# Second products of a dense-computed expert FFN: the order of the two splits on ScalarE and VectorE

**Profile.** One profiled execution on the slowest core, in us unless ns is written; L12 is line 12 of the kernel. 1 busy time (PEld: TensorE's weight loads), 2 busy tenths in 40 slices (PEclk: granted clock), 3 DMA queues, 4 the chain that ended last, 5 costly groups with the idle time before them and its releaser, 6 DMA issues.

```text
span 1991.6 us, 30160 instructions
## 1 busy us (share of the span) xinstructions
PE 1882.2 (95%) x11211; PEld 1688.2 (85%) x11211; DVE 1380.1 (69%) x2885; ACT 836.0 (42%) x1429; POOL 608.5 (31%) x639
## 2 busy tenths in 40 slices
PE   7989988888986999999999999999999999999999
PEld 7866666666654878899999999999999999999999
DVE  5454564554643654389898779999677787878777
ACT  4335434444453543242433456666433333333332
POOL 4024032032141100058888721121222222222221
PEclk9989999999987999999999999999999999999999
DMA  3210211211202642259999978998789999999996
GB/s 120 97 59 31 72 43 50 68 38 55 80 11 94 210 130 81 90 177 344 328 329 325 310 233 327 341 342 300 264 302 320 317 319 320 323 317 322 321 314 235
DMA packets 150961, 416.12 MB, mean 209 GB/s; under 512 B 16000, under 2 KB 64288, under 8 KB 148768
## 3 DMA queue, kind: packets, MB, share of 16 engines
q1 hardware_dynamic: 110784, 269.31, 38.5%
q0 software_dynamic: 40032, 144.89, 22.4%
HBM read 364.55 MB, written 49.58 MB: 208 GB/s over the span
## 4 chain that ended last, share of the span: by engine, by line
PE 63%; issue 1%; DMA 1%; DVE 1%; POOL 1%; ACT 0%; SPq 0%; DVEq 0%; ACTq 0%; POOLq 0%
PE psE L84 21%; PE psE L86 20%; PE psE L85 20%; PE psE L2067 1%; PE psE L2068 1%; PE psE L2028 1%; DVE few_y L1870 0%; DMA raw<-in_peer_v 0%; ACT expert_hi L1521 0%; DMA gates<-mix_gates 0%; DMA mixer_out<-mixed_heads 0%; POOL few_gathered L1634 0%; POOL expert_lo L1640 0%; DVE w_lo L1908 0%; DVE expert_lo L1676 0%
## 5 line engine op out<-in xcount | busy, mean ns | idle before, releaser
L1521 ACT ACTIVATE expert_hi<-raw 128x1024 fp32r<-128x1024 f32 x288 | 305.6, 1061 | 420.9 <-PE psE L86 395.8
L1676 DVE TENSOR_TENSOR expert_lo<-raw,expert_hi 128x1024 fp32r<-128x1024 f32 x214 | 261.8, 1224 | 153.4 <-ACT expert_hi L1521 150.6
L84 PE MATMUL psE<-w_hi,expert_hi 128*128 128x384 f32 x1024 | 350.2, 342 | 7.4 <-DVE w_lo L1908 3.4
L84 PE MATMUL psE<-x2h,expert_hi 128*128 128x384 f32 x1024 | 347.7, 340 | 3.8 <-POOL expert_lo L1640 3.8
L86 PE MATMUL psE<-x2h,expert_lo 128*128 128x384 f32 x1024 | 343.3, 335 | 0.0
L86 PE MATMUL psE<-w_hi,expert_lo 128*128 128x384 f32 x1024 | 343.2, 335 | 0.0
L85 PE MATMUL psE<-x2l,expert_hi 128*128 128x384 f32 x1024 | 343.2, 335 | 0.0
L85 PE MATMUL psE<-w_lo,expert_hi 128*128 128x384 f32 x1024 | 343.0, 335 | 0.0
L1634 POOL DMA_INDIRECT few_gathered<-in_peer_v,picked_expert x128 | 134.0, 1047 | 429.4 <-DVE few_y L1870 388.1
L1640 POOL TENSOR_TENSOR expert_lo<-raw,expert_hi 128x1024 fp32r<-128x1024 f32 x74 | 177.5, 2399 | 162.5 <-ACT expert_hi L1521 160.8
L84 PEld LDWEIGHTS psE<-w_hi,expert_hi 128*128 128x128 f32 x1024 | 192.1, 188 | 30.2 <-issue 23.7
(11 more groups left out here) (339 smaller groups left out, 3439.3 us busy)
## 6 DMA issues: line engine op xcount, KB each, us to landing
raw<-in_peer_u SPq DMA_DIRECT2D x128, 512.0 KB
raw<-in_peer_v SPq DMA_DIRECT2D x128, 512.0 KB
expert_acts<-gelu SPq DMA_DIRECT2D x124, 192.0 KB
gelu<-expert_acts SPq DMA_DIRECT2D x124, 192.0 KB, 2.9
expert_gates<-shared SPq DMA_DIRECT2D x16, 1024.0 KB, 10.9
gates_in<-expert_gates SPq DMA_DIRECT2D x32, 512.0 KB
ring<-in_w_xonly SPq DMA_DIRECT2D x24, 512.0 KB, 3.3
ring<-in_w_full SPq DMA_DIRECT2D x16, 512.0 KB, 3.8
```

The lines of the kernel that those rows point to most:

```text
L84: nc.tensor.matmul(out, sh, mh, start=first, stop=False)
L1521: nc.scalar.activation(wh[:, s % R, :], raw[:, s % R, :], ACT.Copy).then_inc(S["hi_done"], 1)
L1676: v.tensor_tensor(wl[:, s % R, :], raw[:, s % R, :], wh[:, s % R, :].bitcast(F32), ALU.subtract).then_inc(S["lo_done"], 1)
```

**Old kernel.**

| | before |
|---|---|
| time, median of 3 runs (lowest to highest) | 1991.99 us (1990.19 to 1992.56) |
| profiled execution: its own time / span | 1993.32 us / 1991.6 us |
| PE busy | 1882.2 us, 95% |
| VectorE busy | 1380.1 us, 69% |
| ScalarE busy | 836.0 us, 42% |
| POOL (GpSimd) busy | 608.5 us, 31% |
| moved by DMA | 416.12 MB, mean 209 GB/s |

**Computes.**

```python
def peer_ffn(h, w_q, sub_keys, u_tab, v_tab):
    ...
    expert_idx = jnp.take_along_axis(cand_i, pos, axis=-1)   # 128 of 16384 experts for each token
    gate = jax.nn.softmax(top_s, axis=-1)
    ...
    def one_block(args):
        xb, ib, gb = args
        u = u_tab[ib]
        act = jax.nn.gelu(jnp.einsum("td,ted->te", xb, u), approximate=False)
        return jnp.einsum("te,ted->td", act * gb, v_tab[ib])
    ...
```

**Patch.** In each turn of the loop of second products, ScalarE makes `split_w(j + 1)` ahead of `hi(V + j + 3)`, where it came behind it, and VectorE makes `low_w(j + 1)` right behind `weigh(j + 2)` and ahead of `low(V + j + 3)` and of the gathered rows' `few_next`, where it came last. No instruction, wait or buffer is added or removed.

```diff
@@ -1616,10 +1616,10 @@
                     if 0 <= s - 3 - PAIRS_A < PAIRS_B:
                         move(s - 3 - PAIRS_A)
             for j in range(N):
+                if j + 1 < N:
+                    split_w(j + 1)
                 if j + 3 < N:
                     hi(V + j + 3)
-                if j + 1 < N:
-                    split_w(j + 1)
                 if j == GELU_AT:
                     act.wait_ge(S["few_used"], HK)
                     nc.scalar.activation(few_act[:, :], few_act[:, :], ACT.Gelu).then_inc(S["few_gelu"], 1)
@@ -1960,14 +1960,14 @@
             for j in range(N):
                 if j + 2 < N:
                     weigh(j + 2)
+                if j + 1 < N:
+                    low_w(j + 1)
                 if j + 3 < N:
                     low(V + j + 3)
                 if j == GELU_AT + 2:
                     few_weigh()
                 for _ in range(few_upto(j - 1) if j else FIRST_DOTS, few_upto(j)):
                     few_next()
-                if j + 1 < N:
-                    low_w(j + 1)
             for m in range(DC):
                 dve.wait_ge(S["y_done"], m + 1)
                 v.tensor_tensor(h[:, m, :], h[:, m, :], ps[:, m, :], ALU.add).then_inc(S["y_added"], 1)
```

**After the run.** The edit saved 1.3% of the run time.

The change made the kernel faster: 1967.42 us (1965.52 to 1968.80, 4 runs) against 1991.59 us for the kernel before (4 runs), ratio 0.9874 with a 95% interval of 0.9847 to 0.9901. The profiled execution has a span of 1964.9 us, 26.7 us less than the one of before.

What follows compares the result with a forecast made beforehand. The prediction took a chain through ScalarE and VectorE to hold up TensorE's chunks in the second products: 127 x 0.165 = 21 us off 1992 gives 1971 us, plus a few us for late loads, 1973 us expected, range 1967 to 1986.

Steps and rivals of the forecast that it cites:

- TensorE looks full, yet doesn't set the pace alone: Second products: a chunk repeats every 4.325 us, TensorE's own steps need 4.16; a chain through three engines holds weight loads up.
- the sum, 127 chunks with 0.165 us off each, 21 us: Loop of second products: 127 x 0.165 = 21 us off, all on the path that sets the end, 1992 to 1971 us.
- the low parts of the weights come 0.6 us later but harm nothing: VectorE's turn in the second products: these low parts come 0.6 us later, but are made three chunks ahead.
- DMA can follow: Second products: DMA must rise from 320 to about 333 GB/s; a slice before reached 344, so it should, with little room.
- a reserve of 2 us for late loads: Loads in the second products: a few us left for a load that comes late, so 1973 us expected, not 1971.
- the lower bound, 1967 us: Whole kernel: the fast end of the expected range, 1967 to 1986 us.
- The strongest way to the other side: Second products: earlier loads crowd gathered rows, VectorE waits and holds TensorE, some 0.05 us a chunk more, 1998 us; slower 0.04.

**Why the forecast held in its mechanism and was 4 to 6 us short.**

**The main cause, shown.** In the second products, the low part of the next chunk's activations was the last thing in VectorE's turn, at the end of a chain that began when a chunk ended: 1.06 us rounding on ScalarE, 1.23 us low part of the weights, a gathered row of 1.28 us, 0.55 us low part of the activations. It was ready about 4.1 us after that chunk's end, and 0.12 us more passed until TensorE loaded the first weights of the chunk that needs it, while the chunk in between takes TensorE only 4.16 us. So it came a little too late, and the first weight load was held up, 23.1 us in all in 67 chunks. Moved ahead of the low part of the weights and of the gathered row, with its split ahead of the rounding, it is ready 1.1 us after the split begins, and between 1460 and 1960 us no chunk's first weight load is held up. A chunk fell from 4.325 to 4.152 us and the 127 steps from 549.3 to 527.3 us. With VectorE's reordering alone the loop took 527.3 us as well (ratio 0.9893); with only the gathered row taken out of the chain, 526.3 us (0.9888); with ScalarE's reordering alone, which lengthens the chain by about 0.43 us, 575.0 us (1.0112).

**Step: TensorE looks full, yet doesn't set the pace alone.** Right. The forecast put a chunk at 4.325 us by its steady repeat and 4.16 us by the distance of its matmuls, and took the difference as the stall. After the change the repeat was 4.152 us.

**Step: the sum, 127 chunks with 0.165 us off each, 21 us.** Right for the loop. TensorE's second products fell from 557.1 to 536.0 us, 21.1 us. The steps of the low parts lost 22.0 us; 0.9 of them came back in the last chunk, where TensorE now waits for gathered rows that were moved behind, a term that the forecast didn't have. Why so small a lateness costs 0.17 us a chunk follows from the loop's shape: the chain starts at the end of chunk j - 1 and holds chunk j + 1, so it closes over two chunks and any excess is split between them. The kernel with ScalarE's half alone bears that out: 0.43 us more in the chain gave 25.7 / 127 = 0.20 us a chunk.

**Step: the low parts of the weights come 0.6 us later but harm nothing.** Right in that they harm nothing: TensorE waits for none of them between 1460 and 1960 us. They come 0.4 us later: counted from ScalarE's first instruction in the turn, they start after 1.51 us (1601.42 to 1602.93), where it was 1.10 (1602.97 to 1604.07).

**Step: DMA can follow.** Right: 334 GB/s in the loop, where about 333 had been worked out. The slice of 344 GB/s that was to show it could be done belongs to the first products.

**Step that failed: a reserve of 2 us for late loads, 1973 for the 1971 of the sum.** Between 1460 and 1960 us no load of weights came late after the change, and the three of the kernel before had cost 0.7 us at most: with the loads of weights sent one chunk earlier in the old order the loop took 548.6 us against 549.3. Weights are rounded three chunks ahead, so a load some us late eats slack and not time. Only with all loads of the loop one chunk later than in the changed kernel did lateness reach TensorE, and 107.4 us of ScalarE's waiting for weights, with 16.7 of VectorE's for gates and activations, became 3.6 us in the loop. The reserve should have been zero: 21 us off 1991.59 is a ratio of 0.9895, inside the measured interval of 0.9847 to 0.9901, and the forecast with its reserve, 0.9905 of the time before, lies outside it.

**Step that failed: the lower bound, 1967 us, 4 us under the sum.** The measured time was 1967.42 us; the ratio of 0.9874 applied to the 1991.99 us of before is 1966.9, just under it. The gain by medians, 24.2 us, is 3 more than TensorE's second products gave up. In the two profiled executions 5.5 of 26.7 us are gone ahead of those products, 4.3 of them ahead of the first products, with the same code in both. In eight profiled executions, of the kernels before and after and of the variants, whose code up to there is the same, the first products began at 835.1 to 844.7 us, the latest where the mean granted clock of TensorE was lowest (0.972), the earliest where it was highest (0.979). The whole time goes the same way: the kernel before, in 15 runs on one chip, took 1985.04 us at a mean granted clock of 0.979 and 1997.01 us at 0.973. A spread of 9.6 us in a part that the change doesn't touch belongs in the range, on both sides; the forecast had nothing for it. That it makes up the 3 us is the likely reading and not shown: running both kernels again gave a ratio of 0.9863, with an interval of 0.9814 to 0.9912 that holds 21 us and 27 us alike.

**The strongest way to the other side: crowded DMA queues hold VectorE up, 1998 us.** It didn't come. VectorE's waits for gathered rows don't appear among the waits of the changed loop.

**What to carry to other kernels.**

Compare how often a loop repeats with how long its busiest engine needs for one turn at its own step. A gap of 4% in an engine that looks 99% busy was a chain here, and the next question is which instruction that another engine waits for stands behind work that nobody waits for. On an engine that works in the order of the program put what is needed soonest first; as little as one instruction moved ahead is enough once the chain is shorter than the turn, and moving more, or putting it ahead of the start of a longer chain, gains nothing or loses (527.3 us for both engines' halves against 526.3 for one step; 575.0 with ScalarE's half alone).

**What the runs showed of the hardware.**

- Busy matmuls hid a stall of 4%: 475.4 of 480 us busy with 2645 matmuls, 480.0 with 2771. The weight loads told it, 454.95 against 480.00 us.
- The part ahead of the change, the same in all kernels, took 835.1 to 844.7 us up to the first products, and went with the mean granted clock of the execution (0.979 to 0.972).
- DMA delivered 334 GB/s for 480 us on end without TensorE waiting for it; the loads of weights took a median of 6.5 us to land.
